# Layer 0's weight products behind the B gate, twelve stores in flight, and another order of band builds and first loads

**Profiler page.** The page is one execution under the profiler, slowest core; times in us unless marked ns, Lnnn a source line. Parts: engine busy times, 40 slices in busy tenths (PEclk is TensorE's granted clock), DMA queues, the critical chain, the costliest instruction groups (busy, mean ns, idle before and its releaser), DMA issues.

```text
span 3299.0 us, 50341 instructions; the slowest of 8 cores (3275.2 to 3299.0 us)
## 1 busy us (share of the span) xinstructions
PE 3170.5 (96%) x15954; PEld 1511.6 (46%) x16240; DVE 1765.0 (53%) x2906; ACT 1372.0 (42%) x2772; POOL 313.5 (10%) x448
## 2 busy tenths in 40 slices
PE   6599999899999999999999999999999999999998
PEld 2344544444454444444445444454445444454443
DVE  5566436764358533665446743476444853367433
ACT  3265312664137521465315731266413752157421
POOL 1122111121001000121000200011000100002000
PEclk9899999999999999999999999999999999999999
DMA  7965994657855222766867222253335522152221
GB/s 175 169 146 121 213 213 105 157 114 151 167 166 185 89 77 64 189 170 137 188 185 246 101 90 77 77 166 109 115 122 163 183 90 77 64 161 96 78 77 64
DMA packets 234368, 440.06 MB, mean 133 GB/s; under 512 B 112800, under 2 KB 126368, under 8 KB 233888
## 3 DMA queue, kind: packets, MB, share of 16 engines
q1 hardware_dynamic: 208640, 339.29, 31.7%
q0 software_dynamic: 24928, 96.48, 17.7%
q10 hardware_dynamic: 544, 1.05, 0.1%
HBM read 439.90 MB, written 100.66 MB: 164 GB/s over the span
## 4 chain that ended last, share of the span: by engine, by line
PE 88%; DMA 6%; issue 2%; ACT 2%; DVE 2%; SPq 0%; DVEq 0%; POOL 0%; ACTq 0%; POOLq 0%
PE ps L409 49%; PE ps L676 27%; PE ps L583 6%; DMA ybc<-arena 2%; DMA arena<-wts 1%; PE ps L622 1%; PE ps L476 1%; DMA arena<-xT 1%; ACT arena L836 1%; PE ps L603 1%; DMA wvw<-arena 1%; DMA arena<-ybc 1%; PE ps L515 0%; DVE arena L1237 0%; ACT arena L736 0%
## 5 line engine op out<-in xcount | busy, mean ns | idle before, releaser
L409 PE MATMUL ps<-arena 128*128 128x512 bf16 x8087 | 1801.0, 380 | 17.8 <-DMA arena<-wts 5.4
L409 PEld LDWEIGHTS ps<-arena 128*128 128x128 bf16 x8256 | 805.3, 98 | 974.6 <-issue 20.4
L676 PE MATMUL ps<-arena 128*128 128x512 bf16 x4016 | 883.4, 379 | 4.2
L1285 DVE TENSOR_TENSOR arena<-arena 128x512 bf16<-128x512 f32 x512 | 354.3, 692 | 505.2 <-ACT arena L932 505.2
L676 PEld LDWEIGHTS ps<-arena 128*128 128x128 bf16 x4096 | 400.6, 98 | 482.5
L932 ACT ACTIVATE arena<-ps 128x512 f32<-128x512 f32 x512 | 305.5, 597 | 553.2 <-PE ps L409 545.0
L736 ACT ACTIVATE arena<-arena 128x512 bf16<-128x512 f32 x392 | 239.6, 619 | 684.0 <-DVE arena L1316 679.4
L1027 DVE TENSOR_TENSOR arena<-arena 128x512 f32<-128x512 f32 x392 | 268.5, 689 | 140.5 <-ACT arena L736 138.1
L1314 DVE TENSOR_TENSOR arena<-ps,arena 128x512 f32<-128x512 f32 x128 | 88.5, 691 | 419.7 <-PE ps L676 419.7
L882 ACT ACTIVATE arena<-arena 128x512 bf16<-128x512 f32 x256 | 184.4, 720 | 125.0 <-DVE arena L1237 122.3
L583 PE MATMUL ps<-arena 128*128 128x512 bf16 x992 | 234.5, 379 | 1.7
(11 more groups left out here) (85 smaller groups left out, 1664.5 us busy)
## 6 DMA issues: line engine op xcount, KB each, us to landing
arena<-wtb SPq DMA_DIRECT2D x230, 512.0 KB, 4.7
arena<-wts POOLq DMA_DIRECT2D x170, 512.0 KB, 10.3
arena<-xT SPq DMA_DIRECT2D x78, 512.0 KB, 8.1
wtb<-arena SPq DMA_DIRECT2D x78, 512.0 KB, 10.2
arena<-wbf SPq DMA_DIRECT2D x60, 480.0 KB, 4.9
arena<-waq SPq DMA_DIRECT2D x32, 512.0 KB, 9.1
arena<-wvw SPq DMA_DIRECT2D x32, 512.0 KB, 7.4
outT<-arena SPq DMA_DIRECT2D x32, 512.0 KB, 5.1
```

The source lines that it names most:

```text
L409: ins = e.matmul(ps, lhsT=w3[:, k, jj * 128:(jj + 1) * 128], rhs=rhs(k), start=(k == 0), stop=(k == 7))
L676: ins = e.matmul(ps, lhsT=wk(p, 128)[:, k % 16, :], rhs=part(hid, k, s), start=(k == 0), stop=(k == 31))
L1285: e.tensor_tensor(out=part(hid, cc * 4 + j, s), in0=t.full, in1=t.full, op=ALU.mult).then_inc(hidd.hit(*key), 1)
```

**Old kernel.**

| | before |
|---|---|
| median of 3 runs | 3296.15 us (3295.7 to 3481.45) |
| the profiled execution: its time, its span | 3300.56 us, 3299.0 us |
| TensorE (PE) matmul | 3170.5 us, 96% of the span |
| VectorE (DVE), ScalarE (ACT), GpSimd (POOL) | 1765.0, 1372.0, 313.5 us |
| granted TensorE clock of the cores | 0.990 to 0.993 |
| chain that ended last | PE 88%, DMA 6%, issue 2%, ACT 2%, DVE 2% |
| PE busy in us 0 to 240, by stretches of 40 | 12.36, 35.98, 25.45, 20.73, 36.81, 35.00 |

**Computes.**

```python
# per layer; x: (8, 4096, 1024) float32, mem: (8, 256, 1024)
z = rms_norm(h, norm_mix_g) @ w_in                # 1024 -> 2560
b_a, c_a, h_a, v_b, g_b = split(z, 5 x 512)
y_a = b_a * causal_dwconv(c_a * h_a, conv_a_w)    # 3 taps
glu = v_b * sigmoid(g_b)
cb  = causal_dwconv(glu, conv_b_w) + conv_b_bias  # 31 taps
y_b = silu(layer_norm(cb, ln_b_g, ln_b_b))
h = h + concat(y_a, y_b) @ w_out
q = rms_norm(h, norm_x_g) @ w_q;  k, v = split(rms_norm(mem, norm_mem_g) @ w_kv, 2)   # 4 heads of 256
h = h + (softmax(q k^T / 16) v) @ w_xo
h = h + square(relu(rms_norm(h, norm_ffn_g) @ w_up)) @ w_down     # 1024 -> 4096 -> 1024
```

**Modification.** The fold of layer 0 goes behind the B gate in the programs of TensorE, ScalarE, VectorE and GpSimd and in the order of the ring, and in that first pass the sums of the layer norm (`norm_sums`) are taken within the second C and H stage instead of in the B gate. Twelve stores may be under way instead of four. SyncE issues the stores of the fold's products (`keep`) behind the regrouping transfers `y_out` and `y_in`. VectorE builds the bands at other places, and at the start SyncE issues all four loads of the first half of x, then those of the vectors, the second half and the lags; the first weight load waits for the first piece of x.

```diff
+NST = 12
+BANDS_AT = ({(0, 3): (0,), (1, 0): (1, 2), (1, 1): (3,), (1, 2): (4,), (1, 3): (5, 6)},
+            {(0, 2): (0,), (0, 3): (1,), (1, 0): (2,), (1, 1): (3,), (1, 2): (4,), (1, 3): (5, 6)})
@@ load_order
+        seq += [weight(n, nlayers, c) for c in (C_B, C_C + 1, C_H + 1, C_B + 1)]
         if n == 0:
             for hd in range(4):
                 seq += kv(0, hd) + (prod(0, hd - 1) if hd else [])
             seq += prod(0, 3)
-        seq += [weight(n, nlayers, c) for c in (C_B, C_C + 1, C_H + 1, C_B + 1)]
@@ store slots (also in stored and store)
-        st = [signal(f"st{i}", 16) for i in range(4)]
+        st = [signal(f"st{i}", 16) for i in range(NST)]
@@ TensorE: taps, gate_b, the main loop
+                        if n == 0 and (jp, s, jj) == (1, 0, 0):
+                            norm_sums(n)
...
-                if jp == 0:
+                if jp == 0 and n:
                     norm_sums(n)
...
                 conv(n)
-                if n == 0:
-                    fold(0)
                 gate_b(n, 0)
                 taps(n, 1)
                 gate_b(n, 1)
+                if n == 0:
+                    fold(0)
                 attend(n)
@@ ScalarE
-            for i in (1, 3):
-                e.dma_start(out=h[0].r3(2 * i, 2 * i + 2), in_=xT3[:, 2 * i:2 * i + 2, 0:T]).then_inc(xa[i].hit(0), 16)
             touch(AF.Square)
-            q.wait_ge(vld, 0)
...
                 conv(n)
+                swish_and_taps(n)
                 if n == 0:
                     fold(0)
-                swish_and_taps(n)
@@ VectorE: gates, taps, the start, the main loop
-                        if n < nlayers and s:
-                            build_band(q, n, j + 2)
-                        elif 0 < n < nlayers and j >= 2:
-                            build_band(q, n, j - 2)
+                        if n < nlayers:
+                            for cc in BANDS_AT[n > 0].get((s, j), ()):
+                                build_band(q, n, cc)
...
                 taps2(n, 1, 0)
+                if n < nlayers:
+                    build_band(q, n, 8)
                 taps2(n, 1, 1)
                 if n < nlayers:
-                    for cc in range(6, NT):
-                        if cc not in BP:
-                            build_band(q, n, cc)
+                    build_band(q, n, 10)
...
-            for cc in range(2):
-                build_band(q, 0, cc)
...
                 conv(n)
+                gate_b(n)
                 if n == 0:
                     fold(0)
-                gate_b(n)
@@ fill
-                elif p:
-                    for i in range(2 if p == 1 else 4):
+                else:
+                    for i in range((1, 2, 4, 4)[p]):
                         q.wait_ge(xa[i], 0)
@@ SyncE
-            e.dma_start(out=vec.full, in_=vecs).then_inc(vld.hit(0), 16)
-            e.dma_start(out=lagf.full, in_=lags[0]).then_inc(lagd.hit(0), 16)
             for s in range(NS):
                 for i in range(4):
-                    if s == 0 and i % 2:
-                        continue
                     if s:
                         q.wait_ge(xa[i], 0)
                     e.dma_start(out=h[s].r3(2 * i, 2 * i + 2), in_=xT3[:, 2 * i:2 * i + 2, s * T:(s + 1) * T]).then_inc(xa[s * 4 + i].hit(0), 16)
+                if s == 0:
+                    e.dma_start(out=vec.full, in_=vecs).then_inc(vld.hit(0), 16)
+            e.dma_start(out=lagf.full, in_=lags[0]).then_inc(lagd.hit(0), 16)
+            q.wait_ge(ldp[3], 3)
             e.dma_start(out=cstf.full, in_=cst).then_inc(cld.hit(0), 16)
...
-                if n == 0:
-                    for hd in range(4):
-                        keep(0, hd)
-                save(n, C_B, C_C + 1, C_H + 1, C_B + 1)
...
                 y_in(n, 3)
+                if n == 0:
+                    for hd in range(4):
+                        keep(0, hd)
+                save(n, C_B, C_C + 1, C_H + 1, C_B + 1)
```

More of the change, by code:

```diff
@@ L343, in stored @@
         def stored(kind, cid):
-            return st[store_at[(kind, cid)] % 4]
+            return st[store_at[(kind, cid)] % NST]
         def slot_free(q, p):
@@ L961, in act_program @@
                 if n == 0:
+                    q.wait_ge(vld, 0)
                     chan(("R", 0, "mix", 0), RA[0], None)
@@ L1427, in store @@
             i = store_at[(kind, cid)]
-            if i >= 4:
-                q.wait_ge(st[i % 4], *store_order[i - 4])
+            if i >= NST:
+                q.wait_ge(st[i % NST], *store_order[i - NST])
             slot = slots[(saved_at[cid] if kind == "f" else place_of[(kind, cid)][0]) % RING].full
@@ L1443, in store @@
                 src = slot[:, 0:2048].rearrange("p (i r) -> p i r", r=512)
-            q.e.dma_start(out=out, in_=src).then_inc(st[i % 4].hit(kind, cid), 16)
+            q.e.dma_start(out=out, in_=src).then_inc(st[i % NST].hit(kind, cid), 16)
         def pool_program(q):
```

**Effect.** About level: a run takes 0.31% less time than it did.

The changed kernel takes 3286.7 us (median of 9 runs; lowest 3284.07) against 3296.4 us before (median of 9; lowest 3294.96). The ratio is 0.9969, with a 95% interval of 0.9958 to 0.998: faster by about 10 us. A few runs of every kernel had one die at a lower granted clock and took longer; the ratios leave them out.

A forecast was written before the change was run, and what follows sets the result against it. TensorE was taken to bound the kernel at 96% of the span, so only idle time could be won: some 18 us from earlier first scores plus 2 us from the start order, 3296 - 20 = 3276 us, between 3258 and 3295.

The forecast's parts named there:

- The moved fold: First pass: B gate's 28 us run while fold weights load, regrouping beneath the fold; up to 33 us, taken as some 18.
- its own rule: First scores start about when the transfers ran out before, close to 200 us, as the bytes ahead are the same.
- the DMA engines would stay full: First pass: DMA engines already full, shares 1.04 and 0.96 from 120 to 200 us, falling to 0.28 only afterwards.
- The way to the other side: First pass: products stored behind the regrouping stall the fold and reach scores late; 33 us lost with some 10 more, 3306 us.
- The wait for the regrouped output: First pass, in the projection: regrouping runs beneath the fold instead of in front of the projection, removing a 5.22 us wait.
- The start: Kernel start: the other order of loads, with nothing beside the first half of x, may give 2 us more.
- The steady passes stay as they are: Passes beyond the opening stretch: no change in time, so only the 20 us come off 3296 us.

**Why the prediction was right in direction and twice too large.**

The kernel became faster by 10 us, 3296.4 to 3286.7 us, where 20 were forecast (3276 us, with a range of 3258 to 3295). The main cause of the measured outcome is two moves of about 5 us each. One is the fold of layer 0 behind the B gate: with the weight stores left in front of the regrouping the kernel took 3291.67 us, a ratio of 0.9983. The other is the stores of the B gate stage's weights behind the regrouping, which act in the fourth pass: the kernel before with that one line moved took 3291.01 us, a ratio of 0.998. Within the intervals the two add up to the whole.

- **The moved fold, forecast at 18 us, was worth about 5.** This is the step that failed. The forecast let the B gate's 28 us of matmuls run while the fold's weights arrive, and put the first score, at 218.41 us before, at the time when the transfers had run out, taken as close to 200 us. That time was misread: on that core the transfers ended at about 213 us (a share of 0.61 from 210 to 215 us and 0.00 after), so by its own rule the forecast had 5 us and not 18 (that 5 were measured does not prove the rule). It also held that the DMA engines would stay full. They did not: their share was 0.65 from 140 to 160 us, before it went back to 1.06. The fold starved because its third head's weights need the ring slot of the first head's product, whose store stood in SyncE's program behind a regrouping store of 22 to 27 us on seven of the eight cores. TensorE waited 13.0 to 18.9 us there. With the first two heads' stores put between the regrouping transfers, that wait fell to 6.7 to 8.7 us, which shows that the order cost about half of it. The wait that is left begins with a slow store: on one core it was issued at 134.64 us and let its slot be loaded again only at 149.36. The total, 3283.27 us, was not clear of the 3286.7.
- **The way to the other side was named, and came true in part.** The prediction said that the fold might stall on a late regrouping because the products are stored behind it, and put it at 3306 us. The stall came on every core, but it only used up what the overlap had won: the first projection starts at a mean of 183.0 us, and with fold and stores back, and the new start kept, at 183.9. What is left lies in the projection. The wait for the regrouped output, 5.22 us of the forecast, is gone as forecast (6.8 us in the mean with fold and stores back, none as changed), but waits of 3.9 us for the projection's own weights have come in its place: from the first projection to the down projection it takes 231.0 us, and 234.6 with fold and stores back.
- **The start, forecast at 2 us, brought nothing.** The first matmul comes at 17.78 us in place of 24.35 (slowest core of each kernel) and the convolution 1.6 us earlier in the mean, but with fold and weight stores back and the start kept as changed the kernel took 3295.07 us, a ratio of 1.0; and with the start alone put back it took 3282.16 us. Twelve stores in flight did nothing either: with four, 3285.53 us. The band builds were not put back by themselves.
- **"The steady passes stay as they are" was wrong.** The line that moves the weight stores does nothing in the first pass, where those weights are not stored, and acts in the fourth. There its stretch from output projection to down projection fell from 205.8 to 200.9 us, and the prediction had no term for it. By luck the missed 5 us stood in for part of the missing 13 of the fold, so the total was nearer than its parts.

**What to carry to other kernels.**

When work is moved so that transfers hide it, look at what the transfers wait for, not at the share of the DMA engines alone, and read from short stretches when the transfers end: a ring slot that must be stored before it is loaded again ties the loads to the program order of the engine that issues the stores. Put transfers that a waiting engine needs (here the regrouping) ahead of stores that nobody waits for soon, and see to it that a store that frees a slot does not stand behind either (here that halved the wait, with no gain in the total that is clear of the noise); and read what a moved line does in every pass, not only in the one that the change is about.

**What the runs showed of the hardware.**

In these traces a 256 KB transfer from one queue took up to nine times its usual time while another queue held loads of 512 KB. The DMA view of the changed kernel on core 1, from 110 to 160 us: first the queues (packets, MB, share of the 16 engines), then the issues (size of one, median us to landing):

```profile
q0 software_dynamic: 1507, 5.45, 67.8%
q1 hardware_dynamic: 4001, 1.91, 14.5%
...
arena<-wts POOLq DMA_DIRECT2D x6, 512.0 KB, 15.6
ybc<-arena SPq DMA_DIRECT2D x4, 256.0 KB, 8.0
```

In that window GpSimd's weight loads hold 67.8% of the engines' time and SyncE's transfers 14.5%. A regrouping store has a median of 3.0 us over the whole run and 26.3 us at most. In the kernel before a delay of that size fell on the first head's second product, whose store (wvw) stands in the chain with 25.25 us; with the products' stores earlier it fell on the fourth regrouping store. In these traces the long stores are those issued while several weight loads were queued; the regrouping store issued once they had run out, at 154.11 us, took 4.30 us. Which store is hit goes by its place in time: GpSimd issues three weight loads at 124 to 126 us and a fourth 3 us later. On the three cores where the third regrouping store was issued 1 to 2 us ahead of them, SyncE was past it in 3.5 to 4.8 us and the fourth took the delay; on the four cores where it was issued 0.5 to 1.0 us behind the first of them, it took 23 to 27 us itself, and on the eighth, 0.3 us behind, the two shared it (10.9 and 14.6 us).

The Trainium skill ("DMA: Bandwidth & Descriptors", section "Queues, rings and completion order") says that each DMA engine alternates between the queues that it has work for, and that a transfer's semaphore lands only after every earlier write of that engine, across its queues. The second rule fits a store that is seen as done only when the loads ahead of it are; the traces agree as far as 26.26 us against 4.30 us goes, but no run here separates the two rules.
